# Three inverse steps moved to VectorE, the steps of a period put in a new order, and token halves exchanged for heads 4 to 7

## Chip, cores and metric

One Trainium2 chip, all 8 cores, one launch. Every core runs the same program. The time is device microseconds of the slowest core. Below, PE is TensorE, DVE is VectorE, ACT is ScalarE, POOL is GpSimd and SP is SyncE, which issues nearly all DMAs.

## What is computed

One step of a hybrid encoder layer for a prompt of 16 + 2048 tokens and a sample of 32 tokens, D = 1024, all in float32. Only the lines that matter here:

```
proj = hp @ w_in                       # q, k, v, gate z, decay a, strength b, window attention
q, k, v = silu(short_conv(...))        # 4 taps
g = -exp(a_log) * softplus(a + dt_bias); beta = sigmoid(b)
# gated delta rule, 8 heads, blocks of 64 tokens, exact:
A = strict(beta * (k k^T) * decay);  T = I + A
u = T^-1 (beta * v - beta * exp(G) * k S);  S = exp(G_end) S + (k * decay_to_end)^T u
...
h = LN(alpha*h + mix @ w_o);  h = LN(alpha*h + relu(h @ w1)^2 @ w2)
```

The state S goes from block to block, so this part can't be split over tokens.

## The kernel before

There are three stages, each with its own semaphores, which are cleared between them (`clear_semaphores`: four engines clear a quarter each, one instruction for each semaphore).

Stage a (`keys_stage`) is the subject. The frame of tokens is 18 tiles of 128; tile 17 (`SAMPLE`) holds the 32 sample tokens. Keys and values of all tiles are projected on every core, in 6 blocks of 3 tiles. A block has 9 products (gates, 4 of keys, 4 of values), each of 8 x 3 matmuls with 384 columns (288 to 292 in the last block). The work is cut into 18 periods of 3 products (p = 0 to 17) and 4 "own" periods for the core's own columns. In a period PE runs 9 pieces of the products (`fill(0)` to `fill(8)`), and between them short steps of a software pipeline that works on several tiles at once: tile `n = p + 3` is turned, tile `f = p - 3` is in the front part (decays, `key_products`, the matrix A), tile `t = p - 5` is solved and updates the state. The period of a tile is written out by hand, in an order of its own for each engine; each engine and the SP queue work strictly in that order, and wait on semaphores.

For a tile, A goes as follows. DVE writes it in `decayed_keys`. ACT stores it to DRAM with 4 DMAs (`to_lanes`). SP loads it back with one head and one 32-block on each partition (`load_lanes`: 1 + 4 DMAs, waits for `at_out`). POOL inverts the 32-blocks in 31 steps of two dependent instructions (`inverses`, lines 1682 and 1684), SP stores and reloads the result (`store_inverses`, `load_inverses`). Two periods after the front part, DVE turns it (`turn_even`, L1147), PE multiplies pairs of 32-blocks (`pair_rows`, `pair_update`) to a 64-block inverse, and the two 64-token halves of the tile are solved one after the other: `residue`, `solve_head`, `copy_head`, `carry_over`, `take_over`, `solve_rest`, `update`, `state_update`, `new_state`. In `solve_head` all 8 heads use partitions 0 to 63, in `solve_rest` partitions 64 to 127.

The rows of k, v and q go through one buffer, `row`. ACT evacuates a product with a first tap into it (`evacuate_conv`, L1439), DVE adds three taps (`convolve`, L1072), ACT applies SiLU to the whole buffer in the next period (`silus`, L1475, with a table load on both sides), and SP stores it (`store_rows`, L583). ACT may write to the buffer again when that DMA has landed:

```
if batch:
    act.wait_ge(s["row_out"], rows_stored(ROWS[batch - 1]))
last = act.activation(out[:, 0:w], bank[:, 0:w], ACT.Copy, scale=tap)
...
last.then_inc(s["evacuated"], 1)
```

PE may start the third product of a period (`fill(6)`) when the first has been evacuated, as they share a PSUM bank (`left_bank(g - 2)`). In periods with p % 3 = 0 the first product is that of the gates, which ACT evacuates with three instructions (L1454 to L1456) and no wait for `row_out`. The sample's inverse is computed by DVE in the last period (`last_inverses`, L1209 and L1211).

## Time and profile before

| | us |
|---|---|
| median of 3 runs (lowest, highest) | 952.69 (951.64, 979.78) |
| the profiled execution's own time | 955.23 |
| its span on the slowest core (core 3) | 953.1 |
| spans of all cores | 938.2 to 953.1 |
| stage a, from the first instruction to DVE's last | 613.4 |
| stage b, and stage c | 624.5 to 730.8, and 733.2 to the end |
| busy in the span: PE, DVE, ACT, POOL | 806.0, 601.6, 466.7, 404.0 |

The profiled execution was 2.5 us above the median and 2.1 us longer than its span. The periods of stage a are told apart by the start of `turn_values` (L803) on PE, which opens a period, or of `scale_values` (L1142) on DVE, which follows it by half a microsecond: period 5 begins at 135.8, period 6 at 172.4 (DVE), period 15 at 415.2, the own periods at 492.6, the last of them at 577.8.

### The profile page before, as it was taken

How to read it: one execution, taken by the hardware profiler on the slowest of the kernel's cores; microseconds unless marked ns; L12 is line 12 of the kernel's file. 1: busy time of each engine (PE TensorE's matmuls, PEld its weight loads, DVE VectorE, ACT ScalarE, POOL GpSimd, SP SyncE). 2: the span in 40 equal slices, each digit the busy share in tenths (PEclk: the TensorE clock that was granted, in tenths of full speed). 3: DMA queues.
4: the chain of work that ended last, by engine and by line, in shares of the span. 5: the costliest groups of instructions: out<-in, count | busy, mean ns of one | idle time of the engine just before them, and what ended most of it. 6: DMA issues, size and time to landing. Idle time of an engine off the chain costs nothing. (4 is left out here: it accounts for less than half of the span.)

```text
span 953.1 us, 19673 instructions; the slowest of 8 cores (938.2 to 953.1 us)
## 1 busy us (share of the span) xinstructions
PE 806.0 (85%) x7102; PEld 725.4 (76%) x7102; DVE 601.6 (63%) x1326; ACT 466.7 (49%) x1301; POOL 404.0 (42%) x1044
## 2 busy tenths in 40 slices
PE   1576988999999999998989997549994999999994
PEld 0565777888888778877878886448762899999993
DVE  5755666778778877864767666536553566655554
ACT  3464774675566566655554550045331454543331
POOL 0621157878878878887788780152000000000000
PEclk9976997999899999999999797757997788899998
DMA  5614434342443443436455445360001855565531
GB/s 165 191 35 117 127 91 124 102 111 76 114 116 83 111 105 88 106 84 155 104 147 158 113 126 180 112 188 13 1 34 55 285 159 173 160 188 180 179 92 46
DMA packets 129834, 114.22 MB, mean 120 GB/s; under 512 B 69293, under 2 KB 111957, under 8 KB 129738
## 3 DMA queue, kind: packets, MB, share of 16 engines
q1 hardware_dynamic: 110154, 110.60, 40.6%
q10 hardware_dynamic: 19584, 2.36, 1.7%
q8 instruction: 57, 0.93, 0.4%
q14 instruction: 39, 0.32, 0.1%
HBM read 93.28 MB, written 21.48 MB: 120 GB/s over the span
## 5 line engine op out<-in xcount | busy, mean ns | idle before, releaser
L1682 POOL TENSOR_TENSOR a_lane_t<-a_lane_a,a_lane_n 128x60 f32<-128x60 f32 (+24 forms) x511 | 178.9, 350 | 100.9 <-DMA a_lane_a<-scratch_at_lanes 61.2
L183 PE MATMUL a_product<-a_h_hi,a_w_hi 128*128 128x384 f32 (+4 forms) x544 | 199.8, 367 | 5.4 <-ACT a_row L1439 3.8
L1684 POOL TENSOR_TENSOR a_lane_n<-a_lane_n,a_lane_t 128x60 f32<-128x60 f32 (+24 forms) x511 | 177.2, 347 | 40.0
L184 PE MATMUL a_product<-a_h_lo,a_w_hi 128*128 128x384 f32 (+4 forms) x544 | 182.2, 335 | 0.0
L185 PE MATMUL a_product<-a_h_hi,a_w_lo 128*128 128x384 f32 (+4 forms) x544 | 181.8, 334 | 0.0
L183 PEld LDWEIGHTS a_product<-a_h_hi,a_w_hi 128*128 128x128 f32 x544 | 110.5, 203 | 16.2 <-ACT a_row L1439 4.5
L2596 DVE TENSOR_TENSOR c_w_lo<-c_raw,c_w_hi 128x1024 fp32r<-128x1024 f32 x64 | 78.4, 1225 | 64.0 <-ACT c_w_hi L2541 64.0
L184 PEld LDWEIGHTS a_product<-a_h_lo,a_w_hi 128*128 128x128 f32 x544 | 111.6, 205 | 0.1
L185 PEld LDWEIGHTS a_product<-a_h_hi,a_w_lo 128*128 128x128 f32 x544 | 111.1, 204 | 0.1
L1072 DVE SCALAR_TENSOR_TENSOR a_row<-a_pre,a_taps,a_row 128x384 f32<-128x384 f32 (+2 forms) x156 | 93.9, 604 | 10.3 <-ACT a_row L1439 6.1
L2541 ACT ACTIVATE c_w_hi<-c_raw 128x1024 fp32r<-128x1024 f32 x64 | 67.4, 1054 | 44.5 <-PE c_product L185 39.5
L183 PE MATMUL c_product<-h_t_hi,c_w_hi 128*128 128x260 f32 x256 | 77.7, 304 | 0.0
L185 PE MATMUL c_product<-h_t_hi,c_w_lo 128*128 128x260 f32 x256 | 77.6, 303 | 0.0
L184 PE MATMUL c_product<-h_t_lo,c_w_hi 128*128 128x260 f32 x256 | 77.6, 303 | 0.0
L183 PE MATMUL c_product<-c_mid_hi,c_w_hi 128*128 128x260 f32 x256 | 72.9, 285 | 0.0
L185 PE MATMUL c_product<-c_mid_hi,c_w_lo 128*128 128x260 f32 x256 | 72.3, 283 | 0.0
L184 PE MATMUL c_product<-c_mid_lo,c_w_hi 128*128 128x260 f32 x256 | 72.1, 282 | 0.0
L1403 ACT ACTIVATE a_h_hi<-a_turn 128x512 fp32r<-128x512 f32 (+2 forms) x36 | 20.1, 560 | 105.5 <-PE a_turn L750 105.4
L183 PEld LDWEIGHTS c_product<-h_t_hi,c_w_hi 128*128 128x128 f32 x256 | 55.4, 216 | 1.7 <-issue 1.7
L184 PEld LDWEIGHTS c_product<-h_t_lo,c_w_hi 128*128 128x128 f32 x256 | 55.4, 216 | 0.0
L185 PEld LDWEIGHTS c_product<-h_t_hi,c_w_lo 128*128 128x128 f32 x256 | 55.4, 216 | 0.0
L750 PE MATMUL a_turn<-k_masks,a_x 128*128 128x128 f32 (+1 forms) x136 | 25.2, 315 | 27.6 <-DVE a_x L1045 16.8
(282 smaller groups left out, 1710.3 us busy)
## 6 DMA issues: line engine op xcount, KB each, us to landing
c_raw<-in_w_ff SPq DMA_DIRECT2D x64, 512.0 KB, 3.6
a_lane_a<-scratch_at_lanes SPq DMA_DIRECT2D x72, 128.0 KB, 3.1
a_x<-in_x SPq DMA_DIRECT2D x16, 512.0 KB, 4.3
a_own_landed<-in_w_own SPq DMA_DIRECT2D x10, 512.0 KB, 5.4
a_raw<-in_w_kv SPq DMA_DIRECT2D x9, 512.0 KB, 8.0
k_kc<-scratch_proj SPq DMA_DIRECT2D x18, 256.0 KB, 4.0
a_vc<-scratch_proj SPq DMA_DIRECT2D x18, 256.0 KB, 3.5
scratch_proj<-a_row SPq DMA_DIRECT2D x8, 576.0 KB, 3.5
```

What stands on the lines that cost most here:

```text
L183: pe.matmul(out, w_hi, x_hi, start=first, stop=False)
L184: pe.matmul(out, w_hi, x_lo, start=False, stop=False)
L185: return pe.matmul(out, w_lo, x_hi, start=False, stop=last)
L750: last = pe.transpose(turn_bank[:, k * P:k * P + w], x_of(t)[:, j * P:j * P + P], ident[0:w, 0:w])
L1072: last = dve.scalar_tensor_tensor(out, pre[:, p, k:k + n], taps[:, un, k:k + 1], out, ALU.mult, ALU.add)
L1403: act.activation(h_hi[:, 4 * half:4 * half + 4, at_col:at_col + w], heads4(turn_bank)[:, :, 0:w], ACT.Copy).then_inc(s["hi_done"], 1)
L1682: pool.tensor_tensor(term, left, right, ALU.mult).then_inc(s["lane_steps"], 1)
L1684: pool.tensor_tensor(here, here, term, ALU.add).then_inc(s["lane_steps"], 1)
L2541: act.activation(w_hi[:, n % SPLIT, :, :], raw[:, n % STAGED, :, :], ACT.Copy).then_inc(s["w_hi_done"], 1)
L2596: dve.tensor_tensor(w_lo[:, n % SPLIT, :, :], raw[:, n % STAGED, :, :], w_hi[:, n % SPLIT, :, :].bitcast(F32), ALU.subtract).then_inc(s["w ...
```

## The change

Nothing of the result changes. Eight things are done:

- For each tile after the first, DVE does the first 3 of the 31 inverse steps (`first_inverse_steps`, 6 instructions), POOL the other 28. POOL also inverts the sample's tile (`inverses(SAMPLE)`), instead of DVE in the last period.
- For heads 4 to 7 the two 64-token halves of a tile stand exchanged (not in the sample's tile). Keys, values, queries and gate rows are loaded with 3 DMAs instead of 1, gates are stored with 4 instead of 2; masks for the exchanged order are two more constants. Heads 0 to 3 and 4 to 7 are then solved on different halves of the partitions, and the matmuls alternate between them (`IN_TURN`). `sum_gates` has 4 matmuls instead of 2; `take_over`, `copy_head`, `copy_gates` and the end column are two instructions instead of one; `gate_o` in stage b has 3 for two of its three tiles.
- PE: `key_products` comes before `pair_rows`; all steps of the solve stand one or two pieces later, `state_update` at the very end of the period.
- DVE: `new_state` of the tile before opens the period; `turn_even` stands behind two convolutions and the statistics; `norm_gain` goes ahead of `decayed_keys`, `norm_shift` behind it; the first convolution ahead of `take_over`.
- ACT: `copy_pair_rows` comes from DVE; the order is then `normalise`, `to_lanes`, `place_pair`, `silus`, the first evacuation, `high`, `copy_head`. Before it was `place_pair`, `silus`, `normalise`, `to_lanes`, the evacuation, `copy_head`, `high`.
- SP: in periods 3 to 17 `load_lanes` goes ahead of `store_rows` and `load_values`.
- The store of `conv_tails` is issued in the last period instead of at the end of the stage.
- `clear_semaphores` clears ranges from SP alone.

```diff
+            runs.append([num, num + 1])
     with nc.Block() as block:
         @block.sync
         def _(sp):
...
-
-        @block.scalar
-        def _(act):
-            for sem in sems[1::4]:
-                act.sem_clear(sem)
...
+            for first, end in runs:
+                sp.sem_clear(range(first, end))
...
+HEAD_LOADS = 48
+
+
+def load_by_heads(sp, dst, src, first, signal, swapped):
+
+    turned = (CHUNK, 0) if swapped else (0, CHUNK)
+    sp.dma_start(dst[0:CHUNK], src[0:CHUNK, :, first:first + P]).then_inc(signal, 16)
+    for at, chunk in zip((0, CHUNK), turned):
+        sp.dma_start(dst[CHUNK:P, :, at:at + CHUNK], src[CHUNK:P, :, first + chunk:first + chunk + CHUNK]).then_inc(signal, 16)
+
+
+def early(h):
+
+    return slice(0, CHUNK) if h < HEADS // 2 else slice(CHUNK, P)
+
+
+def late(h):
+
+    return slice(CHUNK, P) if h < HEADS // 2 else slice(0, CHUNK)
+
+
+IN_TURN = (0, 4, 1, 5, 2, 6, 3, 7)
 
...
 
-        return 2 * ((SMALL - 1) * t + j - EMPTY)
-
-    def lane_step(t, j):
+        if t == 0:
+            return 2 * (j - EMPTY)
+        return 2 * (SMALL - 1 - EMPTY + (SMALL - 1 - FIRST_STEPS) * (t - 1) + j - FIRST_STEPS)
+
+    def lane_started(t, j=FIRST_STEPS):
...
             if t >= 3:
                 sp.wait_ge(s["ks_full"], t - 2)
-            sp.dma_start(kc[:, t % 3, :, :], io["proj"][K_UNIT:K_UNIT + 4, :, t * P:t * P + P].rearrange("u p c -> p u c")).then_inc(s[f"kc_in{t % 3}"], 16)
+            load_by_heads(sp, kc[:, t % 3, :, :], io["proj"][K_UNIT:K_UNIT + 4].rearrange("u p c -> p u c"), t * P, s[f"kc_in{t % 3}"], t < SAMPLE)
 
...
                     store_plain(g)
+            if p < PERIODS and f is not None:
+                load_lanes(f)
             if p - 1 in ROWS:
                 store_rows(p - 1)
             if f is not None:
                 load_values(f)
+            if p >= PERIODS and f is not None:
                 load_lanes(f)
...
             if p == PERIODS + 3:
                 load_first_bias()
+                sp.wait_ge(s["conv_done"], len(CONVS))
+                sp.dma_start(io["conv_tails"], tails[:, :, :, :]).then_inc(stored["tails_out"], 16)
                 load_first_rows()
-                store_last_inverses()
...
                 for i in range(OWN_STAGED):
                     load_own_weights(i)
-        for g in products(PERIODS + OWN_PERIODS - 1):
-            if g in PLAIN:
-                store_plain(g)
+        *sooner, latest = products(PERIODS + OWN_PERIODS - 1)
+        for g in sooner:
+            store_plain(g)
+        store_last_inverses()
+        load_last_inverses()
+        store_plain(latest)
         sp.wait_ge(s["product_done"], KV + len(OWN_UNITS))
         for i in range(3, 7):
             sp.dma_start(kept.staged[i][:, :], io["w_o"][WO_ORDER[i]]).then_inc(stored[f"wo_in{i}"], 16)
...
 
             pe.wait_ge(s["gates_copied"], by(f, 2))
-            pe.matmul(inv[:, 0:HEADS], upper, gate[:, 0, 0:HEADS], start=True, stop=True)
-            rows = gate[:, :, :].rearrange("p a c -> p (a c)")[:, 0:CUM_ROWS]
-            pe.matmul(inv[0:CUM_ROWS, P:2 * P], rows, upper, start=True, stop=True).then_inc(s["cum_full"], 1)
+            second = upper_turned[:, :] if f < SAMPLE else upper
+            rows = gate[:, :, :].rearrange("p a c -> p (a c)")
+            pe.matmul(inv[:, 0:4], upper, gate[:, 0, 0:4], start=True, stop=True)
+            pe.matmul(inv[:, 4:HEADS], second, gate[:, 0, 4:HEADS], start=True, stop=True)
+            pe.matmul(inv[0:64, P:2 * P], rows[:, 0:64], upper, start=True, stop=True)
+            pe.matmul(inv[64:CUM_ROWS, P:2 * P], rows[:, 64:CUM_ROWS], second, start=True, stop=True).then_inc(s["cum_full"], 1)
 
...
 
             pe.wait_ge(s["rn_done"], by(t, 2))
-            for h in range(HEADS):
-                last = pe.matmul(one1[0:64, h * HD:h * HD + HD], nn[t % 2][0:64, h, :], rn[0:64, h, :], start=True, stop=True)
+            for h in IN_TURN:
+                last = pe.matmul(one1[early(h), h * HD:h * HD + HD], nn[t % 2][early(h), h, :], rn[early(h), h, :], start=True, stop=True)
             last.then_inc(s["y_head_full"], 1)
...
             pe.wait_ge(s["y_head_copied"], t + 1)
-            for h in range(HEADS):
-                last = pe.matmul(one2[64:P, h * HD:h * HD + HD], at[t % AT_RING][0:64, h, 64:P], y_head[0:64, h, :], start=True, stop=True)
+            for h in IN_TURN:
+                last = pe.matmul(one2[late(h), h * HD:h * HD + HD], at[t % AT_RING][early(h), h, late(h)], y_head[early(h), h, :], start=True, stop=True)
             last.then_inc(s["low_full"], 1)
 
...
                 spread_gates(f)
                 turn_keys(f)
             fill(0)
+            fill(1)
+            if f is not None:
+                key_products(f)
+            fill(2)
             if t is not None:
                 pair_rows(t)
-            fill(1)
+            fill(3)
             if t is not None:
                 pair_update(t)
-            fill(2)
-            if f is not None:
-                key_products(f)
-            fill(3)
+            fill(4)
             if t is not None:
                 from_state(t)
-            fill(4)
+            fill(5)
+            if n is not None:
+                turn(n, 0)
             if t is not None:
                 solve_head(t)
-            fill(5)
+            fill(6)
             if t is not None:
                 carry_over(t)
-            if n is not None:
-                turn(n, 0)
-            fill(6)
             if gates_tile(p) is not None:
                 turn_gates(gates_tile(p))
+            fill(7)
             if t is not None:
                 solve_rest(t)
-            fill(7)
             if gates_tile(p) is not None:
                 sum_gates(gates_tile(p))
-            if t is not None:
-                state_update(t)
             if n is not None:
                 turn(n, 1)
             fill(8)
+            if t is not None:
+                state_update(t)
 
         HALVES = (range(0, 4), range(4, KT))
 
...
-            dve.tensor_tensor(rn[64:P, :, :], rn[64:P, :, :], heads4(one2, HD)[64:P, :, :], ALU.add).then_inc(s["low_done"], 1)
+            for h in (0, 4):
+                here = rn[late(h), h:h + 4, :]
+                last = dve.tensor_tensor(here, here, heads4(one2, HD)[late(h), h:h + 4, :], ALU.add)
+            last.then_inc(s["low_done"], 1)
 
         def update(t):
...
             dve.wait_ge(s["rel_full"], 1)
             dve.tensor_scalar(rel, one1[0:HEADS, 0:REL], float(HD ** 0.5), None, ALU.mult).then_inc(s["rel_copied"], 1)
 
-        def last_inverses(first, end):
-
-            if first == 0:
-                dve.wait_ge(s["lanes_in1"], by(SAMPLE // 2, LANES_IN))
-                dve.wait_ge(s["conv_done"], len(CONVS))
-            for j in range(first, end):
-                w, n = SMALL - 1 - j, j // SHARES + 1
-                term = last_term[:, 0:n * w].rearrange("l (c r) -> l c r", r=w)
-                _, here, left, right = lane_step(SAMPLE, j)
-                if j:
-                    dve.wait_ge(s["last_steps"], 2 * j)
-                dve.tensor_tensor(term, left, right, ALU.mult).then_inc(s["last_steps"], 1)
-                dve.wait_ge(s["last_steps"], 2 * j + 1)
-                dve.tensor_tensor(here, here, term, ALU.add).then_inc(s["last_steps"], 1)
+        def first_inverse_steps(t):
+
+            dve.wait_ge(s[f"lanes_in{t % 2}"], by(t // 2, LANES_IN))
+            for j in range(FIRST_STEPS):
+                term, here, left, right = lane_step(t, j, lane_first)
+                if lane_started(t, j):
+                    dve.wait_ge(s["lane_started"], lane_started(t, j))
+                dve.tensor_tensor(term, left, right, ALU.mult).then_inc(s["lane_started"], 1)
+                dve.wait_ge(s["lane_started"], lane_started(t, j) + 1)
+                dve.tensor_tensor(here, here, term, ALU.add).then_inc(s["lane_started"], 1)
 
...
         def period(p):
             t, f, n, q, ahead = state_tile(p), front_tile(p), turn_tile(p), norm_tile(p), gates_tile(p)
+            if t:
+                new_state(t - 1)
             if values_tile(p) is not None:
                 scale_values(values_tile(p))
-            if t is not None:
-                turn_even(t)
             slot(p - 1, 1)
-            if t is not None:
-                copy_pair_rows(t)
             slot(p - 1, 2)
             if q is not None:
                 statistics(q)
+            if t is not None:
+                turn_even(t)
+            if p and norm_tile(p - 1) is not None:
+                norm_gain(norm_tile(p - 1))
+            if f is not None:
+                strengths(f)
+                decayed_keys(f)
             if q is not None:
                 norm_shift(q)
             if f is not None:
-                strengths(f)
-                decayed_keys(f)
                 left_keys(f)
+            if p and norm_tile(p - 1) is not None:
+                norm_rows(norm_tile(p - 1))
             if t is not None:
                 residue(t)
-            if p and norm_tile(p - 1) is not None:
-                norm_gain(norm_tile(p - 1))
-                norm_rows(norm_tile(p - 1))
+            slot(p, 0)
             if t is not None:
                 take_over(t)
-            slot(p, 0)
+            if ahead is not None:
+                copy_gates(ahead)
             if n is not None:
                 low(n, 0)
-            if ahead is not None:
-                copy_gates(ahead)
+            if f:
+                first_inverse_steps(f)
+            if p % 3 == 1:
+                gate_sums(p // 3)
             if t is not None:
                 update(t)
-            if p % 3 == 1:
-                gate_sums(p // 3)
             if ahead is not None:
                 copy_sums(ahead)
-            if t is not None:
-                new_state(t)
             if n is not None:
                 low(n, 1)
...
                 left_keys(f)
-            if last:
-                last_inverses(14, 19)
             residue(t)
             slot(p, 0)
             for i in splits[0:1]:
                 own_weights_low(i)
             if last:
-                last_inverses(19, 25)
+                last_residue()
             take_over(t)
             for i in splits[1:2]:
                 own_weights_low(i)
             if ahead is not None:
                 copy_gates(ahead)
-            if last:
-                last_inverses(25, SMALL - 1)
+            if f is not None:
+                first_inverse_steps(f)
             update(t)
             if ahead is not None:
                 copy_sums(ahead)
-            if last:
-                last_residue()
...
-            if t is not None:
-                place_pair(t)
             if p == 0:
                 slot(p, 0)
                 weights_high(5)
             if q is not None:
                 rstd(q)
-            if p - 1 in ROWS:
-                silus(p - 1)
-                act.preload_act_table_set("natural_log_exp_and_others")
+            if t is not None:
+                copy_pair_rows(t)
             if q is not None:
                 normalise(q)
             if f is not None:
                 to_lanes(f)
+            if t is not None:
+                place_pair(t)
+            if p - 1 in ROWS:
+                silus(p - 1)
+                act.preload_act_table_set("natural_log_exp_and_others")
             if p:
                 slot(p, 0)
+            if p == 0:
+                weights_high(6)
+            if n is not None:
+                high(n, 0)
             if t is not None:
                 copy_head(t)
-            if n is not None:
-                high(n, 0)
-            if p == 0:
-                weights_high(6)
             slot(p, 1)
...
                 silus(p - 1)
                 act.preload_act_table_set("natural_log_exp_and_others")
-            evacuate(gs[0])
             if f is not None:
                 to_lanes(f)
+            evacuate(gs[0])
             for i in splits[0:1]:
...
                 inverses(state_tile(p + 1))
+        inverses(SAMPLE)
         pool.wait_ge(s["bias_in"], 32)
         pool.tensor_tensor(kept.bias[:, :, :], kept.bias[:, :, :], per_head(kept.window[:, :], HEADS), ALU.add).then_inc(stored["bias_done"], 1)
...
-            dve.scalar_tensor_tensor(mixed[:, 0:4, 0:w], heads4(one)[:, :, 0:w], norm_w[:, 0:1], z[:, :, 0:w], ALU.mult, ALU.mult).then_inc(s["mixd_done"], 1)
+            if n == LAST:
+                dve.scalar_tensor_tensor(mixed[:, 0:4, 0:w], heads4(one)[:, :, 0:w], norm_w[:, 0:1], z[:, :, 0:w], ALU.mult, ALU.mult).then_inc(s["mixd_done"], 1)
+            else:
+                whole, first, second = slice(0, P), slice(0, CHUNK), slice(CHUNK, P)
+                for rows_, to, from_ in ((first, whole, whole), (second, first, second), (second, second, first)):
+                    last = dve.scalar_tensor_tensor(mixed[rows_, 0:4, to], heads4(one)[rows_, :, from_], norm_w[rows_, 0:1], z[rows_, :, to], ALU.mult, ALU.mult)
+                last.then_inc(s["mixd_done"], 1)
 
```

## Rows read from the trace of the kernel before

**Rows 1.** Windows: length; busy (instructions) PE, PEld, DVE, ACT, POOL; granted clock; DMA share, GB/s.

```profile
135.84:172.38 36.54, 29.99 (x269) 26.37 (x269) 21.41 (x50) 16.63 (x55) 26.31 (x80) 0.81 0.41 102
172.38:415.20 242.82, 230.62 (x2368) 202.51 (x2367) 184.90 (x434) 148.46 (x484) 193.74 (x550) 0.99 0.41 103
415.20:492.57 77.37, 68.00 (x775) 59.91 (x773) 49.65 (x139) 46.56 (x172) 59.94 (x181) 0.96 0.47 115
492.57:577.76 85.19, 77.43 (x807) 70.31 (x808) 54.17 (x137) 44.24 (x139) 64.36 (x184) 0.92 0.48 132
577.76:613.40 35.64, 24.76 (x257) 22.28 (x256) 26.78 (x85) 1.71 (x4) 4.54 (x1) 0.80 0.48 146
613.40:624.50 11.10, 0.00 (x0) 0.00 (x0) 0.00 (x0) 0.00 (x1) 0.00 (x0) 0.50 0.44 170
730.80:733.20 2.40, 0.00 (x0) 0.00 (x0) 0.00 (x0) 0.01 (x1) 0.00 (x0) 0.50 0.00 0
```

**Rows 2.** Timeline of PE in period 11: start us, duration, line, count, [idle before].

```profile
311.04 0.69 PE L825 MATMUL a_one<-a_nn_even,a_at 32*32 32x32 f32 x32 [0.38 <-DVE a_nn_even L1147]
...
322.81 1.14 PE L853 MATMUL a_one<-a_rn,a_nn 64*64 64x64 f32 x16 [1.41 <-DVE a_rn L1172]
...
326.92 0.42 PE L183 MATMUL a_product<-a_h_hi,a_w_hi 128*128 128x384 f32 x1
...
332.12 0.97 PE L875 MATMUL a_one<-a_u,a_kd 128*64 128x64 f32 x16
...
334.57 0.60 PE L803 MATMUL a_inv<-k_masks,a_vc 128*128 128x128 f32 x4
```

**Rows 3.** Timeline of DVE in period 13.

```profile
362.90 0.76 DVE L1142 TENSOR_TENSOR a_v<-a_inv,a_k_length 128x256 f32<-128x256 f32 x2 [0.17 <-PE a_inv L803]
...
365.15 0.45 DVE L1147 STREAM_TRANSPOSE a_nn_even<-a_nn 128x256 f32<-128x256 f32 x1 [1.49 <-DMA a_nn<-scratch_nn_lanes]
365.52 1.89 DVE L1072 SCALAR_TENSOR_TENSOR a_row<-a_pre,a_taps,a_row 128x384 f32<-128x384 f32 x3
...
370.17 1.27 DVE L1026 BATCH_NORM_STATS2 a_stats<-a_x 32x6 f32<-32x512 f32 x2
...
372.85 2.16 DVE L1132 SCALAR_TENSOR_TENSOR a_at<-a_fr,a_neg_beta,a_at 128x128 f32<-128x128 f32 x8
...
377.27 1.29 DVE L1039 TENSOR_TENSOR a_x<-a_x,a_gain 128x1024 f32<-128x1024 f32 x1
...
387.76 0.42 DVE L1191 TENSOR_TENSOR s_state<-s_state,a_one 128x256 f32<-128x256 f32 x1
```

**Rows 4.** Timeline of ACT: periods 6, 12 and 13; ACTq is its DMA issue.

```profile
158.01 1.81 ACTq L1557 DMA_DIRECT2D scratch_at_lanes<-a_at  x4
...
160.60 0.58 ACT L1439 ACTIVATE a_row<-a_product,a_taps 128x384 f32<-128x384 f32 x1
...
346.53 1.17 ACT L1475 ACTIVATE a_row<-a_row 128x1152 f32<-128x1152 f32 x1
347.71 1.28 ACT L1585 ACT_TABLE_LOAD   x1
...
369.95 0.76 ACT L1494 ACTIVATE a_nn<-a_one 32x256 f32<-32x256 f32 x2
```

**Rows 5.** Timeline of SP, the queue that issues DMAs, periods 6 and 12.

```profile
161.09 0.35 SPq L621 DMA_DIRECT2D a_lane_n<-in_lane_one  x1
161.49 1.81 SPq L623 DMA_DIRECT2D a_lane_a<-scratch_at_lanes  x4
...
347.72 0.38 SPq L583 DMA_DIRECT2D scratch_proj<-a_row  x1
351.22 0.38 SPq L613 DMA_DIRECT2D a_vc<-scratch_proj  x1
```

**Rows 6.** Timeline of DVE, last period: the first instruction of the sample inverse.

```profile
581.86 0.15 DVE L1209 TENSOR_TENSOR a_pre<-a_lane_a,a_lane_n 128x31 f32<-128x31 f32 x1
```

**Rows 7.** Waits of SP: us in total, times, longest us.

```profile
SPq L714 <- DMA out_conv_tails<-a_tails: 6.7, 1, 6.7
```

137 lines of the change are left out of this document (82 added, 55 removed).

## Prediction

> **What bounds the kernel now.** I read the windows by period first, for the length of each stretch beside the busy time of every engine [rows 1]. In periods 6 to 14 a period takes 242.82 / 9 = 27.0 us. PE is busy for 25.6 of them at nearly full clock, DVE for 20.5, ACT for 16.5, POOL for 21.5. So PE is first; the timelines then say what its 1.4 us of idle time are. In period 11 PE waits 1.4 us for DVE's residue ahead of `solve_head`, 0.4 for the turned inverse [rows 2]; in period 13 DVE waits 1.5 us for the inverse's DMA [rows 3]. That is the loop A, DRAM, POOL, DRAM, `turn_even`, which lasts two periods. Both paths are nearly full: PE's own work, and behind it POOL's. In the last period this differs: 35.64 us, PE busy 24.8, DVE 26.8, POOL idle; DVE computes the sample's inverse there. After it come 11.1 us in which no engine works, 6.7 of them SP's wait for the store of `conv_tails` [rows 1, 7].
>
> **The change, part by part.** All sums are made against the profiled execution (955.23 us, 2.5 above the median of the three runs); T is the start of `turn_values` on PE.
>
> *The new order in periods 6 to 14.* I follow the waits of the new order once around.
>
> DVE, up to the end of `decayed_keys` (A): `new_state` 0.42, `scale_values` 0.76, two convolutions 2 x 1.89, statistics 1.27 and 0.2, `turn_even` 0.45, `norm_gain` 1.29, strengths and end columns some 0.6, A itself 2.16: 10.9, so A = T + 11.0 [rows 3]. DVE starts at T, since `state_update` now ends the period, and waits for nothing here. Before, A was done at T + 12.6 in period 13 (375.0 against 362.4, half a microsecond ahead of `scale_values`), because of the wait for the inverse. So the front gains 1.6 us at most, though much was moved ahead of it.
>
> ACT and SP, from A to the evacuation (E) of the period's first product: `norm_shift` 0.2; `to_lanes` until `at_out`, 161.09 - 158.01 = 3.1; `load_lanes` 2.2; then only `store_rows`, which took 3.5 from issue until the next DMA that waits for its landing; then the last instruction of the evacuation, 0.6 [rows 4, 5]. E = A + 9.6 = T + 20.6. Here the change costs: SP stands in `load_lanes` waiting for `at_out`, with `store_rows` queued behind it, and the evacuation waits for that store; behind the evacuation ACT's queue holds `high` and `copy_head`, DVE's the first convolution and `take_over`, and PE waits with `fill(6)`. Before, `store_rows` went out ahead of the lanes and was hidden. ACT's own queue gives a second path: `to_lanes` holds its issue for 1.8, then `place_pair` 0.76, `silus` with two table loads 1.28 + 1.17 + 1.28, evacuation 1.1: A + 7.6. It is earlier, but not by much. The late `place_pair` also holds back `from_state`: A + 2.8, where PE arrives at T + 11.5 (2.3 us idle).
>
> From E to the next T: in period 11 PE took 334.57 - 326.92 = 7.65 from `fill(6)` on. `carry_over` now lies in that stretch (+1.14), `sum_gates` has two matmuls more (+0.2): 9.0. Against it stands the alternation of heads. Nearest rows: `pair_rows`, which already alternates between partition halves, has 32 matmuls in 0.69 (22 ns each); `solve_head`, on one half, 16 in 1.14 (71 ns) [rows 2]. So `carry_over`, `solve_rest` and `state_update` save between 0 and half, 1.5 in all: 7.5 to 9.0. I take 8.2, as DVE is also busy here for about 7 us (convolution, three inverse steps, the update) and only then gets to the next `new_state`.
>
> The Trainium skill (TensorEngine Tiling, Key Properties) says that tiles of the array work independently, weight loads included; by that the end of the range with the saving, 7.5, would hold. It also says that a switch of tiling mode drains the engine, which stands against a gain as small as half a microsecond for each step. The 22 ns of `pair_rows` agree with the first.
>
> A period with a convolution first: 11.0 + 9.6 + 8.2 = 28.8. One with the gates first (p % 3 = 0) has no `row_out` in the way: 11.0 + 0.2 + 1.8 + 0.76 + 3.73 + 1.6 (three instructions like the 0.58 one) + 8.2 = 27.3. Nine periods: 6 x 28.8 + 3 x 27.3 - 1.5 (no statistics in period 14) = 253.2, against 242.8: **+10.4**. Bounds: with `row_out` early the second path gives 26.8 (-12 on six periods), with PE alone see the rivals.
>
> *POOL and the three steps.* POOL has 28 of 31 steps, 2 us less, and no longer sets the period; the DVE steps cost 6 x 0.22 = 1.3 (0.15 for the instruction, the rest until its successor starts [rows 6]) and are in the 7 us above. `copy_pair_rows` off DVE pays for most of it. The wait for the inverse goes; what is late next is E.
>
> *Periods 15 to 17* (292 columns, no statistics): A at T + 9.5, the rest 1 us shorter: 26.1 twice, 24.6 once, 76.8 against 77.4: **0**. *Periods 3 to 5*: the same chain without a solve lengthens 3 and 4 by some 11; period 5 lasts 36.5 with PE busy 30.0, it waits for the first inverse, and gives 6 back: **+5** (0 to 11). *Own periods 18 to 20* keep the order of SP; three waits for the inverse shrink (like the 1.5 in period 13), and the solve steps alternate: 85.2 becomes 80: **-5** (-2 to -10).
>
> *The last period.* The sample's lanes land some 18 us into period 20, 2 more for DVE's steps, 28 steps on POOL 22.5 (28/31 of 25, its 21.5 busy and the gaps): some 19 us into the last period. Store and reload 4.6, last solve and update 3.5: 27.5 to 28 against 35.64: **-7.8** (-4 to -13). DVE is rid of its longest work, PE and the solve of tile 16 fit into that time.
>
> *Stage ends.* The tails' store lands long before: **-6.4** of SP's 6.7. What is left of the 11.1, 4.2 us, is the clearing by four engines of some 30 semaphores each; the end of stage b has 2.4 for half as many. No row shows a range clear: if it costs one instruction, -3.5, -1.2 and -0.8 at the end, **-5.5** in all; if it costs as much as each semaphore by itself, on SP alone, +8. I take the first, since the edit leaves one instruction for a run of numbers. Three instructions in `gate_o`, twice: **+1**. Extra DMA issues on SP: six in a period at 0.4, 2.5 us, while SP waits anyway: 0. Two constants more: 0.
>
> Sum: 10.4 + 0 + 5 - 5 - 7.8 - 6.4 - 5.5 + 1 = -8.3. From 955.2 that is 946.9, from the median 944.4.
>
> **The rivals.**
> 1. *PE sets the period* (faster). If E is not last, because the store lands early and ACT gets through its queue, a period falls to PE's work: 25.6 - 1.5 to 2.0 by alternation, +0.2, +0.7 idle: 25.0. Periods 6 to 14: -18; 3 to 5 and 15 to 17: -9; the rest as above: 955.2 - 51 = 904, 902 by the median; halfway 920. For it: PE is the fullest engine by far, and its known waits are removed. Against: two queues behind A leave PE idle, by addition of durations that hardly vary.
> 2. *The row store is late* (slower). `store_rows` now sits behind five lane loads of 128 KB, in the same DMA queue. At the 103 GB/s of periods 6 to 14 they need 6.2 us, 4 more than their issue: the landing goes from 3.5 to 7.5, 9 periods (those of 4 to 17 with a convolution first, but one) grow by 4 each, +36: 980. It decides from 6.5 us on (3 x 9 = 27). Against: the lane loads are spread over 16 engines whose busy share is 0.41.
> 3. *The alternation saves nothing*: 9.0 instead of 8.2 in 15 periods, +12: 956.
> 4. *The range clear costs as each*: +13 on the sum, 957.
>
> **How the numbers follow.** Forecast 0.40; rival 1 0.33; rival 2 0.15; rivals 3 and 4 together 0.12. Time 944. The range 912 to 972 leaves out the far end of rival 1 and most of rival 2. Two per cent (19 us) is about what a measurement of this kernel tells from no change: faster 0.36 (rival 1 and the lower end of the forecast), within 0.49, slower 0.15.
>
> **What would show it.** Right: periods with p % 3 = 1, 2 of 28 to 29 us and p % 3 = 0 of 27; PE idle ahead of `fill(6)` by about 2 us, released by L1439's successor, with ACT's evacuation starting at the landing of `store_rows`; PE idle ahead of `from_state`; no wait of DVE for the inverse; 16 matmuls of `solve_head` in 0.6; last period 28; SP's 6.7 gone; 1 us between the stages. Wrong: `store_rows` landing ahead of ACT's `silus`, periods near 25 (rival 1), or a landing of over 6 us (rival 2). A TensorE clock that falls in stage a because PE has more gaps would make every number too low: in period 5 and in the last one it was 0.8 [rows 1].

## The result, and the profile after

The changed kernel took 991.37 us (median of 6 runs, 989.9 to 1026.4), against 954.57 for the kernel before on the same chip: ratio 1.038, interval 1.034 to 1.042. The forecast was 944 with a range of 912 to 972. The time is outside the range, and the direction was wrong. The ratios compare fast executions alone; in the slower ones, as the two of over 1020 us here, the cores of one die ran at a lower clock.

The profiled execution took 989.9 us with a span of 988.1. Cut at the same places as in [rows 1], its windows give this (columns as there):

```profile
127.91:158.21 30.30, 20.99 (x124) 18.85 (x123) 17.78 (x48) 15.82 (x55) 6.93 (x20) 0.83 0.44 98
158.21:195.98 37.77, 27.37 (x268) 23.59 (x267) 21.19 (x56) 17.90 (x59) 19.69 (x58) 0.86 0.46 91
195.98:474.64 278.66, 236.86 (x2404) 204.09 (x2403) 187.04 (x497) 157.94 (x510) 179.13 (x506) 0.91 0.36 89
474.64:564.03 89.39, 70.10 (x787) 60.89 (x785) 51.60 (x160) 49.47 (x179) 55.96 (x167) 0.85 0.44 111
564.03:638.52 74.49, 67.64 (x815) 60.86 (x816) 58.21 (x163) 44.62 (x141) 61.52 (x163) 1.00 0.50 135
638.52:667.87 29.35, 19.19 (x257) 16.99 (x256) 13.55 (x24) 1.99 (x5) 20.12 (x54) 0.86 0.68 203
667.87:669.25 1.38, 0.00 (x0) 0.00 (x0) 0.00 (x0) 0.00 (x0) 0.00 (x0) 0.50 1.01 407
777.75:778.35 0.60, 0.00 (x0) 0.00 (x0) 0.00 (x0) 0.00 (x0) 0.00 (x0) 0.50 0.00 0
778.35:988.10 209.75, 191.69 (x1564) 187.85 (x1564) 120.74 (x178) 92.38 (x145) 0.00 (x0) 0.95 0.54 172
```

| stretch | before | after | difference | forecast |
|---|---|---|---|---|
| up to the start of period 4 | 116.4 | 127.9 | +11.5 | 0 |
| periods 4 and 5 | 55.9 | 68.1 | +12.1 | +5 (with period 3) |
| periods 6 to 14 | 242.8 | 278.7 | +35.8 | +10.4 |
| periods 15 to 17 | 77.4 | 89.4 | +12.0 | 0 |
| own periods 18 to 20 | 85.2 | 74.5 | -10.7 | -5 |
| last period | 35.6 | 29.4 | -6.3 | -7.8 |
| between the stages (two gaps) | 13.5 | 2.0 | -11.5 | -6.4 and -4.7 |
| stage b | 106.3 | 108.5 | +2.2 | +1 |
| stage c to the end | 219.9 | 209.8 | -10.1 | -0.8 |

The table compares the slowest core of each kernel, and some stretches differ from core to core. The means over all eight cores, before and after, are 115.6 and 128.4 up to period 4, 20.5 and 29.1 for period 4, 33.8 and 34.7 for period 5, 244.6 and 276.4 for periods 6 to 14, 76.9 and 88.3 for periods 15 to 17, 85.1 and 75.8 for the own periods, and 34.3 and 28.2 for the last. Period 5 alone took 29 to 37 us on the cores of the kernel before and 32 to 40 on those of the changed one, so the 1.9 us that it adds to the table show nothing.

Stage c does the same work in both. In the kernel before the same stretch reads:

```profile
733.20:953.10 219.90, 201.38 (x1564) 197.54 (x1564) 120.70 (x178) 92.32 (x145) 0.00 (x0) 0.88 0.53 164
```

1564 matmuls in both, granted clock 0.88 there and 0.95 here: those 10 us belong to the clock, and not to the change: in the same execution of the kernel before, cores 0 to 3 had 0.88 to 0.90 in stage c and cores 4 to 7 had 0.94 to 0.95.

So the own periods, the last one and the stage ends gained, and all of the loss lies in the stretch up to the end of period 17: +71 on the slowest core, +66 in the means. There PE is idle for longer, and its clock is lower (0.91 in periods 6 to 14, before 0.99). What PE waits for there, in us in all, times and longest:

```profile
PE a_product L175 <- ACT a_row L1485: 18.9, 6, 4.3
PE a_one L887 <- ACT a_nn L1547: 12.6, 7, 2.1
PE a_one L866 <- DVE a_work L1196: 6.2, 4, 4.8
PE a_product L175 <- ACT a_gate_work L1502: 2.5, 3, 1.7
```

The first row is `fill(6)` behind the evacuation of the period's first product (E of the prediction), the second `from_state` behind `place_pair`, the third `pair_rows` behind `turn_even`. VectorE comes late to `turn_even` because the statistics, which now stand ahead of it, wait for the tile of x:

```profile
DVE a_stats L1067 <- DMA a_x<-in_x: 8.6, 4, 5.5
```

In period 11, which answers to [rows 2], the timeline of PE is:

```profile
352.68 0.63 PE L844 MATMUL a_inv<-k_masks,a_vc 128*128 128x128 f32 x4 [0.37 <-DVE a_cum L1143]
...
366.81 1.11 PE L887 MATMUL a_one<-s_state,k_kc 64*128 64x64 f32 x16 [1.52 <-ACT a_nn L1547]
...
369.72 0.68 PE L894 MATMUL a_one<-a_rn,a_nn 64*64 64x64 f32 x16
374.35 0.69 PE L175 MATMUL a_product<-a_h_hi,a_w_hi 128*128 128x384 f32 x1 [3.95 <-ACT a_row L1485]
...
377.53 1.12 PE L901 MATMUL a_one<-a_u,a_at 64*64 64x64 f32 x16
...
381.12 0.68 PE L908 MATMUL a_one<-a_rn,a_nn 64*64 64x64 f32 x16
...
384.88 0.66 PE L844 MATMUL a_inv<-k_masks,a_vc 128*128 128x128 f32 x4
```

`solve_head` takes 0.68 us instead of 1.14 [rows 2]. But PE then stands for 3.95 us, and after that works at the lower level of the clock: the nine matmuls of `fill(6)` begin every 0.32 us instead of 0.17 (374.35 to 377.53), and `carry_over`, which takes 0.68 at full clock, takes 1.12. VectorE, ACT (ACTq is its DMA issue) and SP in the same period answer to [rows 3], [rows 4] and [rows 5]:

```profile
353.50 0.75 DVE L1189 TENSOR_TENSOR a_v<-a_inv,a_k_length 128x256 f32<-128x256 f32 x2
...
361.61 2.16 DVE L1179 SCALAR_TENSOR_TENSOR a_at<-a_fr,a_neg_beta,a_at 128x128 f32<-128x128 f32 x8
```

```profile
364.02 1.82 ACTq L1612 DMA_DIRECT2D scratch_at_lanes<-a_at  x4
365.89 0.77 ACT L1547 ACTIVATE a_nn<-a_one 32x256 f32<-32x256 f32 x2 [0.68 <-issue]
366.68 1.28 ACT L1521 ACT_TABLE_LOAD   x1
367.97 1.17 ACT L1521 ACTIVATE a_row<-a_row 128x1152 f32<-128x1152 f32 x1
...
373.72 0.58 ACT L1485 ACTIVATE a_row<-a_product,a_taps 128x384 f32<-128x384 f32 x1 [2.49 <-DMA scratch_proj<-a_row]
```

```profile
367.10 0.36 SPq L654 DMA_DIRECT2D a_lane_n<-in_lane_one  x1
367.50 1.82 SPq L656 DMA_DIRECT2D a_lane_a<-scratch_at_lanes  x4
369.36 0.42 SPq L612 DMA_DIRECT2D scratch_proj<-a_row  x1
```

Read them as a chain. A ends at 363.77, its stores are issued from 364.02, and two things follow side by side: SP loads the lanes until 369.32, and ACT applies the SiLU until 369.14. Only then, at 369.36, does the row store leave. It lands at 373.7, the evacuation ends at 374.3, and PE goes on.

### The profile page after: what moved, and what is told of

Same layout as the page of the kernel before. It is cut to its first block and busy times, and to the rows that moved or that the text cites. A ratio compares the mean times of both kernels' runs of the same rounds, so it can differ in the third digit from the quotient of the medians.

```text
span 988.1 us, 19842 instructions; the slowest of 8 cores (971.8 to 988.1 us)
## 1 busy us (share of the span) xinstructions
PE 792.5 (80%) x7174; PEld 705.6 (71%) x7174; DVE 601.2 (61%) x1398; ACT 482.0 (49%) x1344; POOL 392.7 (40%) x1004
## 5 line engine op out<-in xcount | busy, mean ns | idle before, releaser
L1741 POOL TENSOR_TENSOR a_lane_t<-a_lane_a,a_lane_n 128x75 f32<-128x75 f32 (+6 forms) x491 | 174.1, 355 | 193.5 <-DVE a_lane_n L1259 116.9
L175 PE MATMUL a_product<-a_h_hi,a_w_hi 128*128 128x384 f32 (+4 forms) x544 | 205.1, 377 | 56.8 <-ACT a_row L1485 37.9
L176 PE MATMUL a_product<-a_h_lo,a_w_hi 128*128 128x384 f32 (+4 forms) x544 | 187.4, 344 | 0.0
L177 PE MATMUL a_product<-a_h_hi,a_w_lo 128*128 128x384 f32 (+4 forms) x544 | 187.0, 344 | 0.0
L1743 POOL TENSOR_TENSOR a_lane_n<-a_lane_n,a_lane_t 128x75 f32<-128x75 f32 (+6 forms) x491 | 170.6, 347 | 38.5
L175 PE MATMUL c_product<-h_t_hi,c_w_hi 128*128 128x260 f32 x256 | 72.7, 284 | 0.0
L176 PE MATMUL c_product<-h_t_lo,c_w_hi 128*128 128x260 f32 x256 | 72.7, 284 | 0.0
L175 PEld LDWEIGHTS c_product<-h_t_hi,c_w_hi 128*128 128x128 f32 x256 | 48.7, 190 | 1.7 <-issue 1.7
L177 PEld LDWEIGHTS c_product<-h_t_hi,c_w_lo 128*128 128x128 f32 x256 | 48.7, 190 | 0.0
L176 PEld LDWEIGHTS c_product<-h_t_lo,c_w_hi 128*128 128x128 f32 x256 | 48.6, 190 | 0.0
```

The costliest lines, as they stand in the source:

```text
L175: pe.matmul(out, w_hi, x_hi, start=first, stop=False)
L176: pe.matmul(out, w_hi, x_lo, start=False, stop=False)
L177: return pe.matmul(out, w_lo, x_hi, start=False, stop=last)
L1741: pool.tensor_tensor(term, left, right, ALU.mult).then_inc(s["lane_steps"], 1)
L1743: pool.tensor_tensor(here, here, term, ALU.add).then_inc(s["lane_steps"], 1)
```

## The experiments

All ratios are to runs of the kernel before on the same chip. The first four runs, the one with the statistics later and the one without steps on VectorE are from one chip, the other four from another, so a comparison of 0.974 with 0.970 or 0.987 is one of ratios, across chips. A "first-convolution period" is one with p % 3 = 1 or 2.

**One queue set free.** The row store ahead of the lane loads on SP:

```diff
-            if p < PERIODS and f is not None:
-                load_lanes(f)
             if p - 1 in ROWS:
                 store_rows(p - 1)
+            if p < PERIODS and f is not None:
+                load_lanes(f)
```

> The changed kernel (991 us) with one thing undone: in SP's order the row store stands ahead of the lane loads again. Theory S (the one in the prediction): the lane loads, 2.2 us of issue, are what holds the row store up, so the twelve periods that start with a convolution lose some 2 us each: 991 - 24 = 967, and the wait of PE ahead of the third product falls by 2 us. Theory A: the row store waits for the SiLU of the same row, which ACT now does only after the stores of A. In the trace of the changed kernel the store leaves 0.2 us (period 11), 0.4 to 0.6 us (periods 10 and 13) and 1.2 to 1.4 us (periods 14 and 8) after the SiLU ends. So the edit gives 0.2 to 1.4 us in a period, some 8 in all: 983.

Measured: 977.24 us, ratio 1.018 (1.012 to 1.025), some 19 us less than the change. That lies between the two expectations. In its period 11, SP and ACT show:

```profile
367.30 0.39 SPq L612 DMA_DIRECT2D scratch_proj<-a_row  x1
367.78 0.43 SPq L654 DMA_DIRECT2D a_lane_n<-in_lane_one  x1
```

```profile
366.10 1.17 ACT L1521 ACTIVATE a_row<-a_row 128x1152 f32<-128x1152 f32 x1
...
370.59 0.58 ACT L1485 ACTIVATE a_row<-a_product,a_taps 128x384 f32<-128x384 f32 x1 [1.24 <-DMA scratch_proj<-a_row]
```

The store leaves 0.03 us after the SiLU ends and lands 3.3 us later (370.59 - 367.30). With the lane loads ahead of it, it landed after 4.4 (373.72 - 369.36). So SP's order has two effects, of different size in each period: 0.2 to 1.4 us until the issue, and 0.1 to 1.1 us until the landing. The 1.1 is that of period 11; in periods 7, 8, 10, 13 and 14 the landing took 3.4 to 3.6 us in the change and 2.8 to 3.4 here. The SiLU is what holds the store up to begin with: in this period it left at T + 15.8 (T on VectorE, 351.48), with SP free.

**The other queue set free.** SiLU early on ACT, SP's order as changed:

```diff
             if q is not None:
                 rstd(q)
+            if p - 1 in ROWS:
+                silus(p - 1)
+                act.preload_act_table_set("natural_log_exp_and_others")
             if t is not None:
                 copy_pair_rows(t)
...
             if t is not None:
                 place_pair(t)
-            if p - 1 in ROWS:
-                silus(p - 1)
-                act.preload_act_table_set("natural_log_exp_and_others")
```

> The changed kernel with one thing undone in another way: ACT applies the SiLU of the last row (with its two table loads) ahead of the copy of the pair rows, not behind the stores of A. SP's order stays, with the lane loads ahead of the row store. Theory A alone doesn't free the store: SP waits for the stores of A, then loads the lanes, then stores the row, so it leaves at T + 16.5 as before: 985 to 991. By theory S likewise 991. A time near 940 would say that the lane loads hold up nothing.

Measured: 988.2 us, ratio 1.031 (1.023 to 1.039), as expected: no clear difference from 1.038. In period 11 (T on VectorE 356.56) ACT's SiLU ended at 365.65, but the store left 6.9 us later, at T + 16.0, behind the lane loads:

```profile
372.52 0.42 SPq L612 DMA_DIRECT2D scratch_proj<-a_row  x1
```

**Both.** The two edits in one.

> Both edits in one: SiLU ahead of the copy of the pair rows, row store ahead of the lane loads. Theory A with S (two queues stand one beside the other, each long enough by itself): the store leaves at T + 9.5 and lands at T + 13.5, the evacuation follows place_pair, PE reaches the third product at T + 17 and waits less than 1 us. Twelve periods lose 3 to 4.3 us of waiting and 1.5 to 2 of matmuls at half clock, less 1 us of PE waiting for the pair rows, which come 2 us later: 991 - 45 = 946 (930 to 960). Theory S alone: no more than the first edit, 967. If the store's landing is not what E waits for, 991.

Measured: 949.73 us, ratio 0.989 (0.982 to 0.996), 0.049 below the change. Alone the edits gave 0.020 and 0.007. SP and the windows of periods 6 to 14:

```profile
341.11 0.39 SPq L612 DMA_DIRECT2D scratch_proj<-a_row  x1
...
345.76 0.36 SPq L654 DMA_DIRECT2D a_lane_n<-in_lane_one  x1
```

```profile
187.38:438.59 251.21, 229.52 (x2404) 198.06 (x2403) 186.47 (x497) 158.66 (x510) 181.33 (x505) 0.94 0.39 100
```

The store leaves 4.65 us ahead of the lane loads, at T + 9.3 (T on VectorE, 331.86), and PE no longer waits ahead of `fill(6)` in periods 6 to 17. These nine periods fall from 278.7 to 251.2 us (in the means from 276.4 to 248.9, against 244.6 in the kernel before). What is left is a wait for the pair rows, whose copy on ACT now stands behind the SiLU:

```profile
343.21 0.69 PE L876 MATMUL a_one<-a_nn,a_work 32*32 32x32 f32 x32 [1.97 <-ACT a_work L1540]
```

**The clock by itself.** The order as changed, with 18 more matmuls in the wait:

```diff
+        def keep_busy(f, g):
+            pe.wait_ge(s["at_done"], by(f, 2))
+            pe.wait_ge(s["gate_exps"], by(f, 3))
+            for k in range(6):
+                three_products(pe, fr[0][:, 0:width(g)], w_hi[:, g % SLOTS, k, :], w_lo[:, g % SLOTS, k, :],
+                               h_hi[:, k, columns(g)], h_lo[:, k, columns(g)], k == 0, k == 5)
...
+            if f is not None and p % 3:
+                keep_busy(f, products(p)[2])
             fill(6)
```

> The changed kernel with its order untouched. In periods with p % 3 = 1 or 2, from the fourth on, PE does 18 more matmuls of 384 columns ahead of the third product, into a bank that is free then; their result is never read. Theory C (part of the loss is the clock: after 3 to 4.3 us idle, the third product's matmuls follow each other every 0.32 us instead of 0.17): PE is busy in the wait, the clock stays at its upper level, and the third product takes 1.6 us instead of 3.2 in nine periods: 991 - 15 = 976, with the evacuation at the same T + 20.8. If the clock is not a matter of PE's idle time: the added matmuls take 3 to 6 us, most of it within the wait: 991 to 1005.

Measured: 994.52 us, ratio 1.038 (1.030 to 1.045): no gain. But period 11 shows what the clock costs:

```profile
362.94:393.63 30.69, 27.34 (x286) 23.88 (x285) 21.41 (x57) 17.20 (x56) 19.37 (x57) 1.00 0.34 88
```

```profile
384.85 0.44 PE L175 MATMUL a_product<-a_h_hi,a_w_hi 128*128 128x384 f32 x1 [1.67 <-ACT a_row L1495]
...
386.61 0.68 PE L901 MATMUL a_one<-a_u,a_at 64*64 64x64 f32 x16
...
392.93 0.66 PE L844 MATMUL a_inv<-k_masks,a_vc 128*128 128x128 f32 x4
```

The clock is 1.00, and from `fill(6)` to the next period PE takes 392.93 - 384.85 = 8.1 us. In the change it took 384.88 - 374.35 = 10.5. So the lower clock costs 2.4 us here, 2.2 in period 14. The period as a whole became only 1.4 shorter, since this time the issue of the four lane loads took 3.35 us instead of 1.82, and the store left 1.6 us later. In period 10, 2.0 us longer, A itself ended 1.6 later, since VectorE waited longer for the tile of x. Period 7, where the wait ahead of `fill(6)` had been short, became 3.9 longer, and periods 4 and 5 together 5.5. The nine periods 6 to 14 took 277.7 us against 278.7. The test tells the price of the clock in a period; that the gain would reach the end is not shown.

**The SiLU late, put into the kernel before.** The converse:

```diff
-            if p - 1 in ROWS:
-                silus(p - 1)
-                act.preload_act_table_set("natural_log_exp_and_others")
             if q is not None:
                 normalise(q)
             if f is not None:
                 to_lanes(f)
+            if p - 1 in ROWS:
+                silus(p - 1)
+                act.preload_act_table_set("natural_log_exp_and_others")
```

> The kernel before with one thing alone of the new order: ACT's SiLU of the last row stands behind normalise and the stores of A, not ahead of them. Theory A (a row store that leaves only after A is what costs): A ends at T + 11.5 to 12.7, the SiLU 5 us later, the store leaves at T + 16.5, lands at T + 20, and the evacuation, 1.5 us behind PE's arrival at the third product (T + 20), holds it up: 2 us in twelve periods, and some 1 us each of clock: 953 + 30 = 983, ratio 1.03. If the loss belongs to another part of the new order (new_state at the front, turn_even behind the convolutions, the exchanged halves): 953 to 960.

Measured: 1033.08 us, ratio 1.072 (1.066 to 1.079), more than twice what was expected. ACT, SP and PE in period 10 (T on VectorE 319.98), and the window of periods 6 to 14:

```profile
334.76 0.85 ACT L1475 ACTIVATE a_row<-a_row 128x768 f32<-128x768 f32 x1
...
339.59 0.58 ACT L1439 ACTIVATE a_row<-a_product,a_taps 128x384 f32<-128x384 f32 x1 [1.90 <-DMA scratch_proj<-a_row]
```

```profile
335.63 0.38 SPq L583 DMA_DIRECT2D scratch_proj<-a_row  x1
```

```profile
340.69 1.96 PE L860 MATMUL a_one<-a_u,a_at 64*64 64x64 f32 x16 [4.34 <-ACT a_u L1501]
```

```profile
189.61:487.56 297.95, 254.03 (x2368) 224.20 (x2367) 185.18 (x434) 148.62 (x484) 193.75 (x563) 0.87 0.38 83
```

One step moved on one engine costs 55 us in nine periods (46 in the means). Here the waiting evacuation does its harm through what is queued behind it: `copy_head` follows it on ACT, and `carry_over`, a piece earlier than in the changed kernel, waits 4.3 us for that, with the clock down again. The load of v and the five of the lanes leave right behind the store, which lands 4.0 us after its issue.

**The wait that was left.** The kernel with both edits, and:

```diff
 # VectorE, behind norm_gain
+            if t is not None:
+                copy_pair_rows(t)
 # ACT, behind the SiLU
-            if t is not None:
-                copy_pair_rows(t)
+            if t is not None:
+                place_pair(t)
             if q is not None:
                 normalise(q)
             if f is not None:
                 to_lanes(f)
-            if t is not None:
-                place_pair(t)
             if p:
                 slot(p, 0)
-            if p == 0:
-                weights_high(6)
             if n is not None:
                 high(n, 0)
+            if p == 0:
+                weights_high(6)
```

> The kernel with both edits (SiLU early, row store ahead of the lane loads), and two steps more: the pair rows are copied by VectorE again, behind norm_gain, and ACT does place_pair ahead of normalise. In its trace PE waits 1.1 to 2.3 us in a period for ACT's copy of the pair rows, which stands behind the SiLU. Theory B (with the row store out of the way PE sets the period, and that copy is the wait that is left): the wait goes, A comes 0.9 us later without anyone waiting for it: 13 periods by 1.8 = 24 us less, ratio to the kernel before from 0.989 to 0.965. Theory D (VectorE, with 0.9 us more in a period of 26, is the next bound): no gain, ratio 0.985 to 0.995.

Measured: 938.88 us, ratio 0.974 (0.970 to 0.979), between the theories. PE's wait is gone, but VectorE's wait for the tile of x has grown from 5.1 us (two times in nine periods) to 20.6, and PE stands behind it for `turn_even` (16.6 us). VectorE's two longest waits from 190 to 460 us:

```profile
DVE a_stats L1067 <- DMA a_x<-in_x: 20.6, 7, 5.1
DVE a_rn L1228 <- PE a_one L901: 19.2, 10, 3.2
```

**The alternation of heads.** The kernel of the run before with

```diff
-IN_TURN = (0, 4, 1, 5, 2, 6, 3, 7)
+IN_TURN = (0, 1, 2, 3, 4, 5, 6, 7)
```

> The kernel of the run before, with the heads of solve_head, carry_over, solve_rest and state_update taken in the order 0 to 7, so that four matmuls in a row use one half of the partitions. If the alternation is what made the 16 matmuls of solve_head fall from 1.14 to 0.68 us: they take 1.1 again, 1.3 to 1.6 us in a period, 15 to 25 us in all where PE sets the period, ratio 0.02 higher. If it is the exchanged halves by themselves or nothing: the same ratio and durations.

Measured: 941.74 us, ratio 0.978 (0.975 to 0.982); the intervals overlap. `solve_rest` in the groups of matmuls of 200 to 480 us (busy time, mean ns of one), first alternating, then in natural order:

```profile
L908 PE MATMUL a_one<-a_rn,a_nn 64*64 64x64 f32 x160 | 6.8, 224 | 0.0
```

```profile
L908 PE MATMUL a_one<-a_rn,a_nn 64*64 64x64 f32 x176 | 11.2, 233 | 0.0
```

That is 42 against 64 ns a matmul. Each matmul is as long as ever; they follow each other sooner. PE was busy for 784.4 us with the alternation and for 795.8 without, but the time differs by 2.9 us, within the intervals: PE's saving mostly turned into waiting. Both kernels have the exchanged halves, whose own effect no run separates.

**The statistics later.** The kernel with ratio 0.974, and on VectorE `statistics(q)` behind `turn_even`, `norm_gain` and `copy_pair_rows`, on ACT `rstd(q)` behind the SiLU.

> The best kernel so far (pair rows copied by VectorE, ratio 0.974), with the statistics of the next tile behind turn_even, norm_gain and the copy of the pair rows on VectorE, and on ACT rstd behind the SiLU. In its trace VectorE waits 1.8 to 5.1 us in eight periods for the tile of x, issued at T + 2 to 4, and turn_even stands behind that: PE waits 1.1 to 4.5 us for it. Theory L (the load of x is what is late next): the wait is covered by 2.5 us of work, and PE's wait for turn_even goes: some 12 us less, ratio 0.96. Theory D (VectorE's own work sets the period): the same ratio.

Measured: 927.29 us, ratio 0.970 (0.963 to 0.977): the fastest kernel of this study, though its interval overlaps that of 0.974, so the ratio alone does not decide between the theories. The trace does for the wait: in the nine periods VectorE's wait for x falls from 20.6 to 2.4 us and PE's for `turn_even` from 16.6 to 0.4, and stage b begins 10.0 us earlier (at 599.2 instead of 609.2, means over the cores); 4.9 of them are gained before period 4. Its nine periods take 242.2 us in the means (247.1 on its slowest core), 2.4 less than in the kernel before: most of what it gains over that kernel, it gains in the own periods (77.0 against 85.1), the last one (28.5 against 34.3) and between the stages.

**No steps on VectorE.** The kernel with ratio 0.974, without the waits of VectorE and POOL that belong to these steps, and

```diff
-SAMPLE, FIRST_STEPS = TILES - 1, 3
+SAMPLE, FIRST_STEPS = TILES - 1, 0
```

> The kernel with the pair rows on VectorE (ratio 0.974), with no inverse steps on VectorE: POOL does all 31 of every tile (28 at the first), the sample's too. Its output is the same. If the three steps are worth what they move: VectorE is rid of 1.3 us in a period, but POOL takes 2 us more, and it need no longer wait for VectorE (1 to 7 us in its trace, ahead of its first instruction). The sum by that: POOL 22 us busy in a period of 27, not the bound, ratio 0.965 to 0.975. If POOL's time to the inverse is what counts (25 us and more for a tile, and two DMA round trips, in two periods): VectorE waits again for the inverse's DMA, ratio 0.98 to 0.99. In the last period the sample's inverse comes 3 to 5 us later.

Measured: 945.66 us, ratio 0.987 (0.982 to 0.992). The number is that of the second case, but its reason did not show: VectorE waited 3.8 us for the inverse's DMA from 190 to 460 us, and periods 6 to 14 took as long as with the steps (means 244.6 and 244.0). The three steps are worth 0.013, about 12 us, and in the means the difference lies in period 5 (38.9 against 34.5), the own periods (81.6 against 77.1) and the last (32.6 against 28.4). POOL waits more with the steps than without. POOL's waits from 190 to 460 us, with the steps and without:

```profile
POOL a_lane_t L1741 <- DVE a_lane_n L1259: 33.0, 10, 7.3
```

```profile
POOL a_lane_t L1738 <- DMA a_lane_a<-scratch_at_lanes: 19.7, 6, 6.9
```

**The ends of the stages alone.** The kernel before with the new `clear_semaphores` and

```diff
                 load_first_bias()
+                sp.wait_ge(s["conv_done"], len(CONVS))
+                sp.dma_start(io["conv_tails"], tails[:, :, :, :]).then_inc(stored["tails_out"], 16)
                 load_first_rows()
```

> The kernel before with two parts of the change alone: clear_semaphores clears ranges from SP, and the store of conv_tails is issued in the last period. By the prediction: 6.4 for the store and 5.5 for the clears, 11.9 us less, ratio 0.9875. By the trace of the changed kernel, in which the stretch without work between stage a and b fell from 11.1 to 1.5 us and the next from 2.4 to 0.7: 11.3 us, ratio 0.988. If something else waits in that place (the last row stores, the weights for stage b), half of it: 0.994.

Measured: 945.14 us, ratio 0.982 (0.977 to 0.987), 12 to 22 us. VectorE at the boundary, whose idle time was 11.2 us in the kernel before:

```profile
625.55 0.06 DVE L2200 MEMSET b_consts<- 128x1 f32 x1 [1.68 <-PEq L166]
```

So two small edits at the edge gained by themselves. Which of them gained how much of the first gap was not separated; in the second, between stages b and c, where no DMA ran, the changed kernel's 0.6 us against 2.4 is the clearing alone. Both are in all the kernels above but the one with the SiLU put late into the kernel before.

## Why the prediction was wrong

**What bounds the kernel** held: two paths nearly full, so that a new order could cost more than it saves.

**The front part** held where VectorE did not wait. In period 11, with T = 352.7 (`turn_values` on PE), A ends at 363.77, T + 11.1 for the forecast 11.0, and the stores, `load_lanes` and `place_pair` stand where the sum has them. But the sum says that VectorE waits for nothing here, and it did: for the tile of x, 5.5 us in period 7, 1.4 in 10 and 0.9 in 13, and 6.5 in period 5. SP issues that load behind the loads of the inverse, in period 7 at T + 2.9.

**E was forecast at T + 20.6** (19.1 in period 14). `fill(6)`, which follows E at once, began at T + 26.8, 22.0, 22.2, 21.7, 21.7 and 20.2 in periods 7, 8, 10, 11, 13 and 14. The chain of addends was right, and three of its terms were too small, in different periods: A, by the wait for x, in 7, 10 and 13; the issue of the five lane loads, 3.0 to 3.4 us instead of 2.2, in 7, 8 and 14; the landing of the store, 4.4 us instead of 3.5, in 11 alone. The landing in period 11 is the mechanism of rival 2 at a quarter of its price (0.9 to 1.1 us instead of 4). The "second path" at A + 7.6 was an error: it let the evacuation follow ACT's queue without the landing of the store of the row whose SiLU stands in that queue. Two queues hold the store, each nearly as long as the other, as the pair of edits shows: 0.020, 0.007, and 0.049 together. So the bound of 26.8 given for an early `row_out` did not exist for this order of ACT.

**From E to the next T was forecast at 8.2 us** and took 10.5. In the other first-convolution periods it took 9.7 to 10.5, and 8.5 in period 7. This term, priced at full clock, is the one that failed in nearly every period. At full clock it takes 8.1 (the run with added matmuls). I had taken the saving of the alternation from it, which is real, and added nothing for PE's idle time ahead of it, which my own sum put at about 2 us: it was 1.8 to 4.3, and after it the clock was at the lower level in all but period 7. The prediction names the clock as what would make the numbers too low, and gives it neither a price nor a chance. [rows 1] had the price: in period 5, where PE stood 6.5 us, and in the last one, the clock was 0.8.

**Periods 6 to 14**, +10.4 forecast, +35.8 measured. The six first-convolution periods took 193.9 us against 6 x 28.8 - 1.5 = 171.3: of these 22.6, 12.4 lie ahead of `fill(6)` (6.2 of them in period 7, nearly all VectorE's wait for the tile of x) and 10.2 behind it. The three with the gates first took 84.7 against 81.9.

**The early periods** 0 to 2 were left out of the sum, and 3 to 5 were put at +5, because period 5 was to give 6 us back, which it did not: +23.6 in all. The row goes through its buffer from period 1 on, and period 4 grew by 8.6 us in the means, period 5 by 0.9. Of the 12.8 up to period 4 (means), the two edits of SiLU and store together take 6.5 away, the statistics put later another 4.9. `weights_high(6)`, which went ahead of `high` in period 0, is 1.0 us of ACT's work. **Periods 15 to 17**, forecast 0: the same wait, 5.2 and 4.6 us of PE in periods 16 and 17, and a clock of 0.85: +12.0. I had shortened the chain for the smaller width. The stores of A took 5.6 and 4.4 us from A's end until SP could load the lanes, instead of 3.1, in period 17 A came at T + 11.3 instead of 9.5, and the clock was lower.

**What was right:** the direction of the own periods, whose order of SP was left alone, though they gained twice the forecast (-10.7 for -5; the clock was 1.00 there against 0.92), the last period (-6.3 for -7.8), the two gaps (-11.5 for -11.1), and the range clear, which cost no more than the sum had it. VectorE's wait for the inverse went in periods 6 to 14, as forecast. Rival 1 fell: PE never set the period. Rivals 3 and 4 fell too. Rival 2 named the right side and the right store, with the wrong size and without the clock.

The Trainium skill (TensorEngine Tiling, Key Properties) says that tiles work independently. The trace agrees: matmuls on alternating halves follow each other after 42 ns instead of 64 to 71. What a drain at a change of tiling mode costs, no run here shows.

## What to carry to other kernels

When a step is moved, follow each buffer it frees, and what it now waits for, not only what it feeds: here the SiLU fed a store that nobody read in a hurry, but whose landing let the next product be evacuated, and one move of it in the kernel before cost 7%. Where two queues hold the same instruction, undoing one shows little (0.020 and 0.007); only both show the size (0.049). And wherever a sum puts an idle time of some us ahead of TensorE's work, add the price of that work at the lower clock, read from a stretch of the profile where it was low.

## What the runs showed of the hardware

After idle stretches of 3.05 to 4.4 us ahead of `fill(6)`, in periods 5 to 14 of the changed kernel, the first matmul took 0.69 us and the next ones began 0.32 us apart. A shorter wait is not safe either: in period 13, after 1.78 us, the first took 0.45 and the spacing changed to 0.32 within 1.2 us, so that `carry_over` took 1.12 again. But in period 7, after 1.79 us, `carry_over` took 0.68. Which wait brings the clock down was not settled. With the wait filled by matmuls of no use, the clock of period 11 was 1.00.

In the last period an update on VectorE, which takes 0.41 us elsewhere, took 4.38 for as long as one large GpSimd instruction ran beside it (660.22 to 664.76):

```profile
660.65 4.38 DVE L1237 TENSOR_TENSOR k_prompt_state<-k_second_state,a_e_end 128x256 f32<-128x256 f32 x1
```

```profile
660.22 4.54 POOL L1752 TENSOR_TENSOR k_bias<-k_bias,k_window 128x2048 f32<-128x2048 f32 x1 [2.03 <-DMA k_window<-in_window]
```

It delays the updates that end stage a, and was not foreseen in the 28 us of the last period. Where the two did not overlap it was short: in the kernel with ratio 0.974 the update came first (608.47, GpSimd's instruction at 612.94) and took 0.42, in the one with both edits they overlapped and it took 4.71. The next update, L1243, which reads a result of TensorE in place of one of its two stored inputs, was not slowed: on core 4 of the changed kernel it took 0.42 at 659.83, inside GpSimd's 659.16 to 663.66.
